# Expert rows added onto the stored residual by accumulating indirect DMA, with a ring of 20 weight places

## The diff under test

The tensor `rows` now has 576 rows, one for each token, and 64 spare ones. `merge` stores the residual x in it and zeros in the spare rows. The token's weight goes with the token's number through the table product, so that each slot has its own weight; ScalarE multiplies the result by it as it leaves PSUM. The scatter now adds its rows to those in HBM (`compute_op=ALU.add`); slots without a token go to the spare rows, instead of being skipped, with weight 0. A scatter waits until the one before it has landed. `combine` loads one row for each token and has no additions left. Since x need not stay in SBUF, two more 1 MiB places lie in its room: 20 places, used one after the other in the order of the pieces, instead of three sets of six. The router's weights are computed before the table and not after it.

```diff
+PLACES = 20
...
+    c["spare"][:, 0] = TOK + r % SLOTS
...
+PIECE_AT = [(0, p) for p in range(4)]
+for _b in range(1, N_EXP - 1):
+    PIECE_AT += [(_b, p) for p in range(4)] * (_b < N_EXP - 2) + [(_b - 1, 4), (_b - 1, 5)]
...
-    c.sets = [[over_w1] + over_attn + over_glu[0:3], over_glu[3:5] + over_high[0:2] + over_low, over_out + [over_high[2], over_glu[5]]]
+    at_x = Region(c.arena, AT_XM, AT_X2_END)
+    over_x = [at_x.take([P, 4, 512]) for _ in range(2)]
+    c.places = ([over_w1] + over_attn + over_glu[0:5] + over_high[0:2] + over_low + over_out + over_x
+                + [over_high[2], over_glu[5]])
...
+        piece(0)
         sp.wait_ge(y_ps, NY)
         sp.dma_start(w_out[:], c.d["w_out"]).then_inc(wo_in, 16)
         sp.wait_ge(attn_ps, 16)
         sp.dma_start(x[:, 0:4], c.d["x"][0:SEQ].rearrange("(i p) d -> p i d", p=P)).then_inc(x_in, 16)
         sp.dma_start(x[0:64, 4], c.d["x"][SEQ:TOK]).then_inc(x_in, 16)
-        piece(0, 1)
-        piece(0, 2)
+        piece(1)
+        piece(2)
         sp.wait_ge(proj_ps, 16)
-        for s, p in ((0, 3), (0, 4), (0, 5), (1, 0), (1, 1)):
-            piece(s, p)
+        for n in range(3, 8):
+            piece(n)
         sp.wait_ge(proj_done, 16)
-        piece(1, 2)
-        piece(1, 3)
+        piece(8)
+        piece(9)
         for i in range(TILES - 1):
+            sp.wait_ge(x_done, 2 * i + 2)
+            sp.dma_start(c.d["rows"][i * P:(i + 1) * P], x[:, i]).then_inc(c.x2_stored, 16)
             sp.wait_ge(h_ready, i + 1)
             sp.dma_start(c.d["h"][i * P:i * P + ROWS[i]], h[0:ROWS[i], i % 2]).then_inc(h_stored, 16)
             sp.wait_ge(h_stored, 16 * (i + 1))
         sp.wait_ge(out_ps, 2 * TILES)
-        for s, p in ((1, 4), (1, 5), (2, 0), (2, 1), (2, 2), (2, 3)):
-            piece(s, p)
+        piece(10)
+        piece(11)
+        sp.wait_ge(x_done, 2 * TILES)
+        last = TILES - 1
+        sp.dma_start(c.d["rows"][last * P:TOK], x[0:ROWS[last], last]).then_inc(c.x2_stored, 16)
+        for n in range(12, 16):
+            piece(n)
+        sp.wait_ge(h_ready, TILES)
+        sp.wait_ge(c.x2_stored, 16 * TILES)
+        piece(16)
+        piece(17)
         sp.wait_ge(m_ready, 1)
-        piece(2, 4)
+        piece(18)
...
+        pool.dma_start(c.d["rows"][TOK:TOK + SLOTS], c.X_rows[:, 0]).then_inc(c.spare_zero, 16)
...
-                mm = pe.matmul(c.ps[0:SLOTS, 6, 0:2 * TABLE], at_slot[0:ROWS[i], j, i],
-                               numbers[0:ROWS[i], j, i].rearrange("p b o -> p (b o)"),
-                               start=j == 0 and i == 0, stop=j == 1 and i == TILES - 1)
+                for half in range(2):
+                    mm = pe.matmul(c.ps[SLOTS * half:SLOTS * (half + 1), 6, 0:2 * TABLE], at_slot[0:ROWS[i], j, i],
+                                   numbers[0:ROWS[i], j, i].rearrange("p b o -> p (b o)"),
+                                   start=j == 0 and i == 0, stop=j == 1 and i == TILES - 1)
...
+            link(dve.tensor_tensor(numbers[:, j, :, :, 0], reached[:, j, :, 0:TABLE],
+                                   ids[:, 0, :, 0:1].broadcast_to(wide10), ALU.mult))
+            link(dve.tensor_tensor(numbers[:, j, :, :, 1], reached[:, j, :, 0:TABLE],
+                                   c.wt[:, j].unsqueeze(2).broadcast_to(wide10), ALU.mult))
...
-        dve.tensor_scalar(c.table[:].rearrange("p b o -> p (b o)"), c.ps[0:SLOTS, 6, 0:2 * TABLE], float(BIG), None, ALU.add).then_inc(c.table_ready, 1)
+        found = c.ps[:, 6, 0:2 * TABLE].rearrange("p (b o) -> p b o", o=2)
+        dve.tensor_scalar(c.table[:, :, 0], found[0:SLOTS, :, 0], float(BIG), None, ALU.add).then_inc(c.table_ready, 1)
+        dve.tensor_scalar(c.table[:, :, 1], found[0:SLOTS, :, 0], float(BIG), c.k("spare")[0:SLOTS], ALU.add, ALU.min).then_inc(c.table_ready, 1)
+        dve.tensor_copy(c.slot_weight[:], found[:, :, 1]).then_inc(c.weights_ready, 1)
...
-        for b in range(AHEAD, FIXED + 1):
-            if b == AHEAD + 1:
-                sp.wait_ge(c.table_ready, 1)
+        for n in range(PLACES, FIXED * PIECES):
+            if n == PLACES + 4:
+                sp.wait_ge(c.table_ready, 2)
                 sp.wait_ge(c.weights_ready, 1)
-                sp.dma_start(c.sets[2][5], c.d["w_exp"][2, 5]).then_inc(c.piece_in[2][5], 16)
-            if b < FIXED:
-                gate_up(b % AHEAD, lambda p: c.d["w_exp"][b, p], 4 * (b - AHEAD))
-            if b > AHEAD:
-                down((b - 1) % AHEAD, lambda p: c.d["w_exp"][b - 1, p], 2 * (b - 1 - AHEAD))
+                sp.dma_start(c.places[PLACES - 1], c.d["w_exp"][PIECE_AT[PLACES - 1]]).then_inc(c.piece_in[PLACES - 1], 16)
+            b, p = PIECE_AT[n - PLACES]
+            if p < 4:
+                sp.wait_ge(gu_used, 4 * b + p + 1)
+            else:
+                sp.wait_ge(down_used, 2 * b + p - 3)
+            sp.dma_start(c.places[n % PLACES], c.d["w_exp"][PIECE_AT[n]]).then_inc(c.piece_in[n % PLACES], 16)
...
-                                    bounds_check=2 * TOK - 1, oob_is_err=False).then_inc(y_stored[q], 16)
+                                    bounds_check=TOK + SLOTS - 1, oob_is_err=True,
+                                    compute_op=ALU.add).then_inc(y_stored[q], 16)
 
         pool.memset(tick[:], 0.0)
-        pool.wait_ge(c.table_ready, 1)
+        pool.wait_ge(c.x2_stored, 16 * TILES)
+        pool.wait_ge(c.table_ready, 2)
         for b in range(FIXED):
             pool.wait_ge(xt_ps, b + 1)
             gather(b % 2, c.table[:, b + 2, 0:1])
             if b >= 1:
                 pool.wait_ge(y_out, 2 * b)
+                if b >= 2:
+                    pool.wait_ge(y_stored[b % 2], b // 2 * 16)
                 scatter((b - 1) % 2, c.table[:, b - 1, 1:2])
         last = FIXED - 1
         pool.wait_ge(y_out, 2 * FIXED)
+        pool.wait_ge(y_stored[(last - 1) % 2], (last + 1) // 2 * 16)
         scatter(last % 2, c.table[:, last, 1:2])
...
+                rows_h = slice(SLOTS * h, SLOTS * (h + 1))
+                act.activation(Y[:, q, h * 512:(h + 1) * 512], c.ps[rows_h, 6 + h, :], ACT.Copy, scale=by[rows_h]).then_inc(y_out, 1)
...
-            for j in range(2):
-                at = j * TOK + i * P
-                sp.dma_start(R[0:ROWS[i], i, j], c.d["rows"][at:at + ROWS[i]]).then_inc(r_in[i][j], 16)
+            sp.dma_start(R[0:ROWS[i], i], c.d["rows"][i * P:i * P + ROWS[i]]).then_inc(r_in[i], 16)
...
-            act.wait_ge(x_done, i + 1)
-            act.activation(y[0:r, i], c.x2[0:r, i], ACT.Square, accum_out=ss[0:r, i:i + 1]).then_inc(sq_done, 1)
+            act.wait_ge(r_in[i], 16)
+            act.activation(y[0:r, i], R[0:r, i], ACT.Square, accum_out=ss[0:r, i:i + 1]).then_inc(sq_done, 1)
...
-        def add_rows(i):
-            x = c.x2[0:ROWS[i], i]
-            for j in range(2):
-                dve.wait_ge(r_in[i][j], 16)
-                ins = dve.scalar_tensor_tensor(x, R[0:ROWS[i], i, j], c.wt[0:ROWS[i], j, i:i + 1], x, ALU.mult, ALU.add)
-                if j == 0:
-                    link(ins)
-            ins.then_inc(x_done, 1)
-
         dve.wait_ge(g_in, 16)
-        add_rows(0)
         for i in range(TILES):
             r = ROWS[i]
-            x, s = c.x2[0:r, i], ss[0:r, i:i + 1]
-            if i + 1 < TILES:
-                add_rows(i + 1)
+            x, s = R[0:r, i], ss[0:r, i:i + 1]
...
-            "rows": ((2 * TOK, D), F32)}
+            "rows": ((TOK + SLOTS, D), F32)}
```

More of the change, by code:

```diff
@@ L78 @@
     "blkslot": TABLE + 1, "slot": SLOTS, "ids": 4 * TILES, "eslot": 32, "pairno": BLOCKS // 2,
-    "odd": N_EXP,
+    "odd": N_EXP, "spare": 1,
 }
@@ L1570, in merge @@
     w_ssm = region.take([P, 4, D])
-    c.x2 = x = Region(c.arena, AT_XM, AT_X2_END).take([P, TILES, D])
+    x = Region(c.arena, AT_XM, AT_X2_END).take([P, TILES, D])
     h = late.take([P, 2, D])
@@ L1587, in merge @@
     c.table = small.take([SLOTS, TABLE, 2], I32)
+    c.slot_weight = small.take([P, TABLE])
     c.blocks = small.take([1, BLOCKS + 3], I32)
@@ L1612, in merge @@
     M = route.take([P, 3, TILES, 32])
-    nb = route.take([P, 4, 32])
+    nb = small.take([P, 2, 32])
     dest = route.take([P, 2, TILES])
@@ L1618, in merge @@
     at_slot = route.take([P, 2, TILES, SLOTS])
-    be = route.take([1, BLOCKS - N_EXP, 32])
-    bf = route.take([1, BLOCKS + 3])
+    bf = small.take([1, BLOCKS + 3])
     sig_in, wg_in, ws_in, wa_in, wo_in, x_in, rt_in = (
@@ L1640, in merge @@
     turned = route.take([P, 2, TILES])
+    assert route.pos >= 3072 + 6 * 2048
+    be = route.take([1, BLOCKS - N_EXP, 32])
     earlier = Region(c.arena, COFF["causal"] + 2 * TILES * SLOTS, COFF["desc32"]).take([P, TILES + 1, 32])
@@ L1657, in sync, with piece @@
         sp.dma_start(b_route[:], c.d["b_route"]).then_inc(rt_in, 16)
-        def piece(s, p):
-            sp.dma_start(c.sets[s][p], c.d["w_exp"][s, p]).then_inc(c.piece_in[s][p], 16)
-        piece(0, 0)
+        def piece(n):
```

(120 more changed lines are left out.)

## The program it belongs to

```python
# x: residual (576 x 1024); h = rms_norm(x, g_ffn)
# hier_moe(h): the best group of 8 experts, then the top 2 in it
w_assign = (softmax(top_v) * g_w[:, None]).reshape(-1)
# rows sorted by expert, each expert's rows padded to blocks
def expert_block(xb, e):
    return (silu(xb @ w_exp_gate[e]) * (xb @ w_exp_up[e])) @ w_exp_down[e]
moe = zeros((n, 1024)).at[tok_s].add(out[dest] * w_s[:, None])
y = rms_norm(x + moe, g_final)
```

## Where the time went without the edit

| what | value |
|---|---|
| time, median of 3 runs | 1251.62 us (1248.97 to 1253.91) |
| span of the profiled execution | 1259.0 us |
| PE busy | 1048.6 us, 83% of the span |
| DVE busy | 413.0 us, 33% |
| ACT busy | 328.0 us, 26% |
| POOL busy | 251.5 us, 20% |
| DMA queue q1 (all plain loads and stores) | 279.91 MB, 57.8% of 16 engines |
| DMA queue q0 (GpSimd's) | 17.59 MB, 4.3% of 16 engines |
| chain that ended last, by engine | DMA 27%, PE 25%, DVE 3% |
| indirect scatters (`scratch_rows`) | 32, 922 ns of POOL each |

### Its profile

How to read it: one execution, slowest core, us unless ns; L and a number is a source line. 1 busy time by engine, 2 the same in 40 slices (tenths; PEclk the granted TensorE clock), 3 DMA queues, 4 the chain that set the end, 5 groups by cost and what they waited for, 6 DMA issues and landing times.

```text
span 1259.0 us, 17384 instructions
## 1 busy us (share of the span) xinstructions
PE 1048.6 (83%) x6707; PEld 666.5 (53%) x6707; DVE 413.0 (33%) x928; ACT 328.0 (26%) x666; POOL 251.5 (20%) x551
## 2 busy tenths in 40 slices
PE   5999999788987776989999689998787888788770
PEld 5999999656665553767744433333333333233320
DVE  4346536646844443432412441100000000000006
ACT  6433221445642222221010212222222112221222
POOL 0005960388832110000000011111101011111110
PEclk9999999878978876989999779998989989999995
DMA  9322334331018541970050669999999999999966
GB/s 345 136 68 69 108 120 165 104 145 39 2 34 259 180 138 45 363 276 1 14 237 33 258 244 397 393 407 408 403 402 396 407 397 405 402 400 405 413 277 230
DMA packets 74992, 299.66 MB, mean 238 GB/s; under 512 B 12470, under 2 KB 34870, under 8 KB 48406
## 3 DMA queue, kind: packets, MB, share of 16 engines
q1 hardware_dynamic: 65854, 279.91, 57.8%
q0 software_dynamic: 7904, 17.59, 4.3%
q10 hardware_dynamic: 1152, 1.05, 0.3%
HBM read 284.27 MB, written 25.05 MB: 246 GB/s over the span
## 4 chain that ended last, share of the span: by engine, by line
DMA 27%; PE 25%; DVE 3%; issue 2%; SPq 2%; ACT 1%; POOL 0%; POOLq 0%; DVEq 0%
DMA local_tail<-in_w_exp 14%; DMA arena<-in_w_exp 12%; PE ps L2215 6%; PE ps L1788 5%; PE ps L1748 3%; PE ps L1709 3%; PE ps L1758 2%; PE ps L2232 2%; DVE arena L2374 1%; SPq L2124 1%; SPq L2129 1%; PE ps L2202 1%; PE ps L1725 1%; PE ps L1720 1%; PE ps L1778 1%
## 5 line engine op out<-in xcount | busy, mean ns | idle before, releaser
L2215 PE MATMUL ps<-arena,local_tail 128*64 128x512 f32 x760 | 197.5, 609 | 29.1 <-DMA arena<-in_w_exp 22.0
L353 PE MATMUL ps<-local_project 128*128 128x288 f32 (+4 forms) x1608 | 207.1, 291 | 14.8 <-DVE local_project L491 11.4
L353 PEld LDWEIGHTS ps<-local_project 128*128 128x128 f32 (+1 forms) x1608 | 205.5, 185 | 16.0 <-DVE local_project L392 11.3
L2317 DVE SCALAR_TENSOR_TENSOR local_tail<-arena,ps 64x512 f32<-64x512 f32 x32 | 21.7, 679 | 423.0 <-ACT arena L2283 422.9
L2215 PEld LDWEIGHTS ps<-arena,local_tail 128*64 128x64 f32 x760 | 63.5, 139 | 135.5 <-issue 133.9
L2232 PE MATMUL ps<-arena 128*64 128x512 f32 x256 | 93.0, 698 | 30.9 <-DMA local_tail<-in_w_exp 14.1
L2160 POOL DMA_INDIRECT scratch_rows<-local_tail,arena x32 | 29.5, 922 | 388.5 <-ACT local_tail L2291 387.4
L2232 PE MATMUL ps<-local_tail,arena 128*64 128x512 f32 x256 | 91.5, 684 | 13.1 <-DMA local_tail<-in_w_exp 13.1
L2215 PE MATMUL ps<-local_tail 128*64 128x512 f32 x264 | 80.0, 595 | 4.1 <-DMA local_tail<-in_w_exp 3.0
L2291 ACT ACTIVATE local_tail<-ps 64x512 f32<-64x512 f32 x64 | 37.9, 593 | 146.1 <-PE ps L2232 145.3
L2232 PEld LDWEIGHTS ps<-arena 128*64 128x64 f32 x256 | 27.3, 157 | 77.8 <-issue 74.4
(11 more groups left out here) (407 smaller groups left out, 1513.4 us busy)
## 6 DMA issues: line engine op xcount, KB each, us to landing
arena<-in_w_exp SPq DMA_DIRECT2D x127, 1024.0 KB, 29.2
local_tail<-in_w_exp SPq DMA_DIRECT2D x65, 1024.0 KB, 29.4
arena<-in_w_rest SPq DMA_DIRECT2D x9, 1024.0 KB, 5.7
local_attention<-in_cache SPq DMA_DIRECT2D x56, 128.0 KB, 2.4
arena<-in_w_wide SPq DMA_DIRECT2D x6, 1040.0 KB, 4.9
arena<-scratch_sig SPq DMA_DIRECT2D x2, 2304.0 KB, 13.4
arena<-in_x SPq DMA_DIRECT2D x2, 2048.0 KB, 11.5
arena<-in_cache SPq DMA_DIRECT2D x32, 128.0 KB, 2.4
```

The source lines that it names most:

```text
L353: mm = pe.matmul(out, stationary(s, k), moving(m, k), start=k == 0 and a == 0, stop=k == KD - 1 and a == 2)
L2215: mm = pe.matmul(c.ps[SLOTS * u:SLOTS * (u + 1), BANKS[q][u], :], XT[:, 4 * half + k], c.sets[s][2 * half + u][:, k], start=half == 0 and ...
```

## Timing with the edit

Change in run time: +1.4%.

| | before | after |
|---|---|---|
| median of the timed runs | 1252.8 us (1249.0 to 1256.3) | 1271.8 us (1269.9 to 1272.2) |
| ratio, with its 95% interval | 1 | 1.014 (1.0115 to 1.0164) |
| span of the profiled execution | 1259.0 us | 1270.1 us |
| DMA queue q0, MB and share of 16 engines | 17.59, 4.3% | 21.52, 6.5% |
| DVE busy | 413.0 us | 399.9 us |

The change made the kernel slower. Measured again beside the kernel before, on another occasion, it took 1266.7 us against 1254.1, a ratio of 1.0093 (1.0059 to 1.0128). So the loss is 0.9 to 1.4%, 13 to 19 us.

What follows compares the result with a forecast made beforehand. The prediction took the stream of expert weights through the DMA engines to bound the kernel where the change acts. Places -3, last stage -8 and scatters +17 on 1251.6 gave about 1258 us, between 1238 and 1282.

Steps and rivals of the forecast that it cites:

- What bounds it: Experts' stretch, from about 740 us: the expert weight stream keeps the DMA engines busy at some 404 GB/s; added DMA work lengthens it.
- The cost of the scatters: Experts' stretch: all 64 rows moved cost 11 us more over 32 scatters; with the addition 11 to 35 us, 17 taken.
- second pass: Scatters: if the addition's read of its destination counts so, a scatter is 1.5 us and the cost 35 us.
- The two more places: At 720 to 740 us: two more pieces fit, 5.2 us leave the weight stream, 3 us counted.
- The last stage: Kernel's end: without VectorE's additions 21.7 us become about 13; 9 us gain, less 1 for the last scatter's slower landing.
- The sum: Whole kernel: 1251.6 - 3 - 8 + 17, about 1258 us.
- the forecast's three outcomes: Whole kernel's time: chance of faster 0.31, of no change 0.23, of slower 0.46.

## Afterwards

### Why the prediction was right on the direction and short on the size

The main cause of the loss is the accumulating scatter in a stretch that the DMA engines bound: with the addition and the padded rows, the stretch from the first gather to the last group of products took 517.2 us, and 494.8 us with neither; the end of the kernel saved only 8.6 us. With the addition and the move of the empty slots both taken out, the kernel took 1245.0 us; with the addition alone taken out 1248.9; with the empty slots alone skipped 1256.4; the kernel before took 1255.4 beside these. With both in place it took 1271.8 us, and 1266.7 when measured again, beside 1252.8 and 1254.1 for the kernel before. As ratios to the kernel before, that is 0.992, 0.995, 0.999, and 1.009 to 1.014 with both.

**What bounds it: right.** The forecast said that the weight stream sets the time of the experts and that DMA work added there lengthens it. The engines are busy for 1.02 of the time before and after; the rate of all transfers fell from 404 to 392 GB/s, and the share of the weights' queue from 95.7% to 91.0%.

**The cost of the scatters: right in kind, too small; this is the step that failed.** The forecast took 17 us, between 11 us (only the padded rows cost) and 35 us (the addition is a second pass at the full price of a scatter). In the traces, from the first gather to the end of the span, the padded rows without the addition cost 9.6 us (531.9 less 522.3), the addition on real rows alone 11.5 us (533.8 less 522.3), both together 25.3 us (547.6 less 522.3). The rest, 4.2 us, is the addition on the padded rows. In the first and the third figure 1.6 to 1.7 us are no DMA time but a slower last group of products, told below. The timed medians give 11.4 us for the addition on real rows, 21 to 27 us for both together (by the ratios), and only 3.9 us for the padded rows without the addition, so the price of the padded rows is the least certain.

The engines' time between 820 and 1200 us gives an estimate by the row of 4 KB (the shares are rounded to 0.1%): moving a padded row 9.0 ns (0.25 us a scatter for 28 rows), adding a row 8.9 ns (0.57 us a scatter for 64) or 9.7 ns (0.35 us for 36). So a row that is added costs about twice a row that is only moved. For comparison, 4,096 bytes at 404 GB/s are 10.1 ns. Had the forecast taken the second pass in full and priced it by the row at this rate, it would have come to 896 padded rows at 10.1 ns, 9 us, and 2048 additions at 10.1 ns, 21 us: 30 us, about 5 more than measured.

The Trainium skill, "DMA: Bandwidth & Descriptors", section "SDMA does more than copy", says that the inline add combines two streams element by element. The cost here fits that, with 10.7% of the engines' time with the addition and 7.2% without it, for the same rows; no run here shows the second stream itself.

**The two more places: wrong in size.** The forecast counted 3 of the 5.2 us that two pieces less in the stream are worth, since the first gather would meet the added loads. It meets them in full: the gather took 8.54 us, and 3.32 us with the two places taken out again. With them the refill of the ring started 4.6 us later after the gather's issue, and the kernel took 1266.7 us where 18 places took 1267.5. They are worth 0.6 us up to the last products, and nothing in the whole.

**The last stage: right.** 9 us of gain from the additions less 1 for a slower last scatter were forecast, and 8.6 us came: from the start of the last group of products to the end of the span there are 30.5 us (30.6 and 30.3) instead of 39.1 (39.5 and 38.7). The two terms, in the first trace of each kernel: from the first work on the loaded rows to the end of the norm 11.4 us instead of 21.7 (13 were forecast), and from the issue of the last scatter to that of the row loads 4.7 us instead of 3.3. Without addition and padded rows the gain would be 11.6 us; 3.0 us go back. In the first trace of the kernel after, 1.4 us of them are the last scatter (4.7 us against 3.3), and 1.6 us are the last group of products: 5.29 us at a granted clock of 0.69, so in part at the lower level of 1.2 GHz, against 3.65 us at 1.00, the level of 2.4 GHz. TensorE had waited 2.4 us before them in both. It need not be the scatters' doing: the kernel before had either time too (5.35 and 3.65 us in its two traces).

**The sum.** Forecast: -3 -8 +17, 6 us more. Measured from the first gather on: -0.6 for the stream without the scatters' cost, -11.6 for the last stage without it, +25.3 for the scatters with the slower last products, 13.1 us more. The timed runs say 13 to 19 us. That the kernel would end slower, the likeliest of the forecast's three outcomes, came out, by two to three times the 6 us of its middle; the places and the scatters both missed to the same side.

**What is only argued.** Why a span differs by 10 us between executions of one kernel was not tested; the traces show only that most of it lies before the first gather. Why moving the padded rows cost 9.6 us in the traces and 3.9 us in the timed medians stays open beyond the 1.7 us of the last products. Whether holding back the last weight loads until the gather has landed would earn the 5.2 us of the two places was not tried.

### What to carry to other kernels

Where the DMA engines bound a stage, price an accumulating DMA as two moves of each row (measured here for float32 rows of 4 KB scattered to HBM), and price every padded row that is no longer skipped: here some 24 us went into transfers to save 12 us of additions and loads at the end. The same layout with the empty slots skipped costs nothing net (1256.4 us against 1255.4, within the noise), so padding and addition have to be judged apart. Prefetch into idle DMA time is worth its bytes only if nothing on the critical path is issued behind it; look at what is sent next, here a gather of 3.4 us that became 8.5.

### What the runs showed of the hardware

An accumulating scatter does not show in the bytes. The queues of the page, with the addition (the kernel after):

```profile
q0 software_dynamic: 7984, 21.52, 6.5%
...
HBM read 281.92 MB, written 27.67 MB: 244 GB/s over the span
```

and without it:

```profile
q0 software_dynamic: 7984, 21.52, 5.1%
...
HBM read 281.92 MB, written 27.67 MB: 248 GB/s over the span
```

Packets, bytes and the tally of HBM are the same; only the share of the engines' time tells them apart. Moved bytes over the span would have hidden the cause; the share did not.

The issue of a scatter on GpSimd became longer with the addition, 1.43 us and not 0.92:

```profile
L2198 POOL DMA_INDIRECT scratch_rows<-local_tail,arena x32: 1421/1426/1470, 761.5 to 1247.1; - x32
DMA to landing us min/median/max: 2.6/7.9/11.2
```

These are min, median and max in ns of 32 issues of the kernel after, and the time to landing. Without the addition it was 0.93 us, with the padded rows still moved. It was not what bound the experts: GpSimd waited 381.4 us for the results of ScalarE ahead of 29 of its 32 scatters. The landing took 7.9 us in the median, 6.9 without the addition.

The Trainium skill, "DMA: Bandwidth & Descriptors", section "Rules for kernel authors", says that an accumulate reads its destination and writes it later with nothing that holds the bytes in between, and that one has to wait for the earlier DMA's semaphore. This kernel waits, and no run here leaves the wait out. The profile shows GpSimd held by it once, for 7.4 us, and the experts' stretch was as long as before once the addition and the padded rows were out, though the waits were still there.
